# Two-layer HGRN2 and convolution trunk on eight cores: paired last feed-forward chunks in PSUM, new norm places, whole-head score matmuls

**Profiler page.** The page is one execution under the profiler, slowest core; times in us unless marked ns, Lnnn a source line. Parts: engine busy times, 40 slices in busy tenths (PEclk is TensorE's granted clock), DMA queues, the critical chain, the costliest instruction groups (busy, mean ns, idle before and its releaser), DMA issues.

```text
span 1814.0 us, 32085 instructions; the slowest of 8 cores (1804.7 to 1814.0 us)
## 1 busy us (share of the span) xinstructions
PE 1665.2 (92%) x10649; PEld 987.9 (54%) x10649; DVE 1224.3 (67%) x2010; ACT 718.9 (40%) x1370; POOL 325.1 (18%) x235
## 2 busy tenths in 40 slices
PE   5799999959899999999879999998798999999994
PEld 4577777735444444444556676776443444444442
DVE  2577777638666555669867777775586656565788
ACT  3466666633121111123366666765421211111232
POOL 2111221200261000003402222112004500000044
PEclk9999999979999999999988999999899999999996
DMA  9920000444235330252140000006333412220022
GB/s 168 180 87 1 1 1 2 66 87 118 39 60 84 47 47 7 40 72 46 23 84 1 1 1 13 1 1 103 84 101 59 70 36 47 47 47 1 1 84 115
DMA packets 83067, 94.12 MB, mean 52 GB/s; under 512 B 2592, under 2 KB 67160, under 8 KB 82908
## 3 DMA queue, kind: packets, MB, share of 16 engines
q0 software_dynamic: 41728, 52.43, 19.4%
q1 hardware_dynamic: 41180, 39.63, 7.0%
HBM read 126.51 MB, written 17.97 MB: 80 GB/s over the span
## 4 chain that ended last, share of the span: by engine, by line
PE 79%; DVE 7%; issue 5%; DMA 4%; ACT 3%; POOL 2%; DVEq 0%; POOLq 0%; another core or an unknown queue 0%; ACTq 0%; SPq 0%
PE ps L567 25%; PE ps L544 25%; PE ps L431 14%; PE ps L511 4%; PE ps L439 3%; DMA WIN<-w_in 3%; DMA S0f<-sh 2%; PE ps L421 1%; PE ps L520 1%; PE ps L462 1%; DVE R L997 1%; PE ps L464 1%; DVE Bt L1042 1%; POOL GG L1365 1%; DVE E L1026 1%
## 5 line engine op out<-in xcount | busy, mean ns | idle before, releaser
L544 PE MATMUL ps<-XT,F 128*128 128x512 bf16 (+1 forms) x2560 | 496.3, 352 | 31.2 <-ACT XT L858 31.2
L567 PE MATMUL ps<-F,HID 128*128 128x512 bf16 x2176 | 491.5, 383 | 30.8 <-DVE R L1273 26.2
L949 ACT ACTIVATE SQ<-ps 128x512 f32<-128x512 f32 (+1 forms) x320 | 170.4, 533 | 721.1 <-PE ps L544 707.7
L1294 DVE SCALAR_TENSOR_TENSOR HID<-ps,SQ 128x512 bf16<-128x512 f32 (+1 forms) x320 | 194.8, 609 | 296.9 <-ACT SQ L949 295.5
L431 PE MATMUL ps<-XTc,WIN 128*128 128x256 bf16 (+1 forms) x3456 | 380.9, 269 | 14.9 <-DMA WIN<-w_in 13.8
L544 PEld LDWEIGHTS ps<-XT,F 128*128 128x128 bf16 x2560 | 233.1, 99 | 274.5 <-issue 39.9
L567 PEld LDWEIGHTS ps<-F,HID 128*128 128x128 bf16 x2176 | 212.5, 98 | 286.4 <-issue 42.1
L431 PEld LDWEIGHTS ps<-XTc,WIN 128*128 128x128 bf16 x3456 | 321.5, 99 | 58.5 <-issue 16.1
L1273 DVE TENSOR_TENSOR R<-ps,R 128x512 f32<-128x512 f32 x476 | 315.6, 687 | 47.6 <-PE ps L567 46.8
L511 PE MATMUL ps<-WOUT,MIX 128*128 128x512 bf16 x512 | 115.7, 384 | 10.2 <-ACT RST L795 6.8
L1388 POOL TENSOR_TENSOR R<-R,LNB 128x1024 f32<-128x1024 f32 x32 | 80.4, 2530 | 206.9 <-ACT R L850 170.9
(11 more groups left out here) (136 smaller groups left out, 1549.0 us busy)
## 6 DMA issues: line engine op xcount, KB each, us to landing
F<-w_ff POOLq DMA_DIRECT2D x32, 1024.0 KB, 14.3
WIN<-w_in POOLq DMA_DIRECT2D x14, 1024.0 KB, 17.5
R<-xp SPq DMA_DIRECT2D x16, 512.0 KB, 10.1
S0f<-sh SPq DMA_DIRECT2D x32, 256.0 KB, 3.0
hs<-S0f SPq DMA_DIRECT2D x32, 256.0 KB, 2.5
yp<-R SPq DMA_DIRECT2D x16, 512.0 KB, 2.7
WOUT<-w_out POOLq DMA_DIRECT2D x2, 2048.0 KB, 47.9
LNG<-ln_g SPq DMA_DIRECT2D x4, 512.0 KB, 5.7
```

The source lines that it names most:

```text
L544: ins = pe.matmul(ps[t.bank][:, 0:128 * k], lhsT=F1[f][:, dk, fc * 128:(fc + 1) * 128], rhs=XT[b][:, dk, 0:128 * k], start=dk == 0, stop=d ...
L567: ins = pe.matmul(ps[t.bank][:, 0:512], lhsT=HID[u % 2][:, fk, j * 128:(j + 1) * 128], rhs=F2[f][:, fk, half * 512:(half + 1) * 512], star ...
L949: act.activation(out=SQ[fc % 2][:, 0:128 * k], in_=ps[t.bank][:, 0:128 * k], func=AF.Square).then_inc(sq_done, 1)
L1294: dve.scalar_tensor_tensor(out=HID[u % 2][:, fc, 0:128 * k], in0=ps[t.bank][:, 0:128 * k], scalar=0.0, in1=SQ[fc % 2][:, 0:128 * k], op0=A ...
```

**Timings so far.**

| | before |
|---|---|
| median of 2 runs | 1817.01 us (1816.48 to 1817.55) |
| the profiled execution, its own time | 1815.72 us |
| its span on the slowest core | 1814.0 us |
| spans of the 8 cores | 1804.7 to 1814.0 us |
| granted TensorE clock, mean per core | 0.96 |
| TensorE busy | 1665.2 us (92%) |
| VectorE busy | 1224.3 us (67%) |
| ScalarE busy | 718.9 us (40%) |
| GpSimd busy | 325.1 us (18%) |

**Task.**

```python
for l in range(2):                                   # x: (tokens, 1024)
    q, f, i, g, B, C, h = split(x @ w_in[l])         # seven blocks of 512
    # mixer A: 4 heads of 128, state 128x128, chunks of tokens
    scores = einsum('bthk,btshk,bshk->bhts', q, decay, k)   # decay is 0 where s > t
    o = scores @ v + (q * exp(b)) @ state
    S = exp(b_last) * S + (k * exp(b_last - b))^T @ v
    o = o * rsqrt(mean(o * o) + eps) * onorm_g * silu(g)
    # mixer B
    yc = B * conv3(C * h)
    x = layer_norm(ALPHA * x + concat(o, yc) @ w_out[l]) # ln1
    hid = square(relu(x @ w_ff1[l]))                     # 1024 -> 4096
    x = layer_norm(ALPHA * x + hid @ w_ff2[l])           # ln2
```

**Patch.**

1. Sample tile first in the last two chunks, and for chunks 6 and 7 one `ff_down` for both, eight matmuls into one PSUM bank, so one addition to `R` instead of two. `HID` gets a third buffer.
2. Second-norm statistics run right after a tile's last addition; shifts and scales have new places. The last four tiles of layer 0 get theirs inside s = 0 of layer 1, before `gate_products`. Tiles 13 to 15 of layer 1 are shifted one by one.
3. The load of sample state 1 is issued before the wait on `mixc_done`.
4. One 128x128 score matmul a head instead of 64 columns by 64 keys and 64 columns by 128 keys. The masked copy is unchanged.
5. Weight blocks WH, WB and WOUT of the next layer are loaded after the last `ff_down`; WH and WB were loaded after that of unit (6, 4). The first norm of tiles 14 and 15 moves from unit 0 to unit 1 on ScalarE.

```diff
-         + [(c, b) for b in range(5) for c in (6, 7)])
+         + [(c, b) for b in (4, 0, 1, 2, 3) for c in (6, 7)])
 NU = len(UNITS)
+
+PAIRS = NU - 10
 UNIT_AT = {u: m for m, u in enumerate(UNITS)}
 
 FBUF = (0, 1, 2, 0, 1, 0, 1, 2)
 FNTH = (1, 1, 1, 2, 2, 3, 3, 2)
 FUSES = (3, 3, 2)
+
+
+
+SHIFT_AT = {PAIRS + 3: (NPT,), PAIRS + 5: (0, 1), PAIRS + 6: (2, 3), PAIRS + 7: (4, 5), PAIRS + 8: (6, 7),
+            PAIRS + 9: (8, 9, 10, 11)}
+NORM_AT = {m: (tiles[0], len(tiles)) for m, tiles in SHIFT_AT.items()}
+
+
+def down_after(m):
+
+    if m <= PAIRS:
+        return m - 1 if m > 0 else None
+    return m - 1 if (m - PAIRS) % 2 == 0 else None
+
+
+def hid_of(m):
+
+    if m < PAIRS:
+        return m % 2, m - 2
+    return (m - PAIRS + 2) % 3, (None, PAIRS - 2, PAIRS - 1)[m - PAIRS] if m < PAIRS + 3 else m - 3
...
-                    t.take("f2", (l, c, t0 + j, half), 8, 12)
+                    t.take("f2", (l, c, t0 + j, half), 8 if c < 7 else 16, 12)
...
-    HID = [at("HID%d" % k, [128, 4, 512], BF16, eb0 + 4096 * k) for k in range(2)]
+    HID = [at("HID%d" % k, [128, 4, 512], BF16, o) for k, o in enumerate((eb0, eb0 + 4096, u0))]
...
+    def n2(l, i):
+
+        return l * NT + (1 if i == NPT else i + 2)
+
     def f2_end(l, c, b):
 
         t0, k = FBLOCKS[b]
-        return f2_mm, T["f2", l, c, t0 + k - 1, 1].nth
+        return f2_mm, T["f2", l, 7 if c > 5 else c, t0 + k - 1, 1].nth
...
-                    if s < LAST:
-                        pe.matmul(ps[t.bank][0:64, o:o + 64], lhsT=KT[:, h, c:c + 64], rhs=QT[:, h, c:c + 64],
-                                  start=True, stop=True)
-                        ins = pe.matmul(ps[t.bank][:, o + 64:o + 128], lhsT=KT[:, h, c:c + 128],
-                                        rhs=QT[:, h, c + 64:c + 128], start=True, stop=True)
-                    else:
-                        ins = pe.matmul(ps[t.bank][:, o:o + 128], lhsT=KT[:, h, c:c + 128], rhs=QT[:, h, c:c + 128],
-                                        start=True, stop=True)
+                    ins = pe.matmul(ps[t.bank][:, o:o + 128], lhsT=KT[:, h, c:c + 128], rhs=QT[:, h, c:c + 128],
+                                    start=True, stop=True)
...
             def ff_down(l, m):
                 c, b = UNITS[m]
                 t0, k = FBLOCKS[b]
-                u = nU(l, m)
-                f = FBUF[c]
-                pe.wait_ge(f2_ld[f], 16 * nF(l, c))
-                pe.wait_ge(hid_done, 4 * u + 4)
+                units = (m,) if m < PAIRS else (m - 1, m)
+                for u in units:
+                    pe.wait_ge(f2_ld[FBUF[UNITS[u][0]]], 16 * nF(l, UNITS[u][0]))
+                pe.wait_ge(hid_done, 4 * nU(l, m) + 4)
                 for j in range(k):
                     for half in range(2):
                         t = T["f2", l, c, t0 + j, half]
                         fresh(t)
-                        for fk in range(4):
-                            ins = pe.matmul(ps[t.bank][:, 0:512], lhsT=HID[u % 2][:, fk, j * 128:(j + 1) * 128],
-                                            rhs=F2[f][:, fk, half * 512:(half + 1) * 512], start=fk == 0, stop=fk == 3)
+                        for u in units:
+                            f, hid = FBUF[UNITS[u][0]], HID[hid_of(u)[0]]
+                            for fk in range(4):
+                                ins = pe.matmul(ps[t.bank][:, 0:512], lhsT=hid[:, fk, j * 128:(j + 1) * 128],
+                                                rhs=F2[f][:, fk, half * 512:(half + 1) * 512],
+                                                start=u == units[0] and fk == 0, stop=u == m and fk == 3)
...
-                    if m > 0:
-                        ff_down(l, m - 1)
+                    if down_after(m) is not None:
+                        ff_down(l, down_after(m))
...
-            def second_norm(l, b):
-                t0, k = FBLOCKS[b]
-                rstd(t0, k, (mv2_done, nT(l, t0 + k - 1)))
+            def second_norm(l, t0, k):
+                rstd(t0, k, (mv2_done, n2(l, t0 + k - 1)))
                 for i in range(t0, t0 + k):
-                    act.wait_ge(shift2_done, nT(l, i))
+                    act.wait_ge(shift2_done, n2(l, i))
                     act.activation(out=R[:, i, :], in_=R[:, i, :], func=AF.Copy,
                                    scale=RSTD[:, i:i + 1]).then_inc(scl_done, 1)
...
+                    elif l > 0:
+                        second_norm(l - 1, 12, 4)
...
-                    if l > 0 and s == 0:
-                        second_norm(l - 1, 3)
-                        second_norm(l - 1, 4)
...
-                    if m == 0:
+                    if m == 1:
                         first_norm(l, NPT - 2, 2)
...
-                    if m > 2 and UNITS[m - 3][0] == 7:
-                        second_norm(l, UNITS[m - 3][1])
+                    if m in NORM_AT:
+                        second_norm(l, *NORM_AT[m])
...
-                    elif l == 0:
+                    elif l > 0:
+                        for k in range(12, NPT):
+                            second_shift(l - 1, k)
+                    else:
...
-                    if l > 0 and s == 0:
-                        for k in range(12, 16):
-                            second_shift(l - 1, k)
-                        second_statistics(l - 1, NPT)
-                        second_shift(l - 1, NPT)
...
-                            if c == 7:
-                                dve.wait_ge(facc_done, T["f2", l, 6, i, half].nth)
...
+                        if c == 7:
+                            second_statistics(l, i)
+                            if l == DEPTH - 1 and 12 < i < NPT:
+                                second_shift(l, i - 1)
...
-                        if fc == 0 and m >= 2:
-                            dve.wait_ge(*f2_end(l, *UNITS[m - 2]))
+                        if fc == 0 and m >= 2 and past is not None:
+                            dve.wait_ge(*f2_end(l, *UNITS[past]))
+                        if fc == 0 and m == PAIRS:
+
+                            for k in (2, 3):
+                                dve.wait_ge(hs_st[k], 16 * 4 * (l + 1))
...
-                        if counted is not None:
-                            second_statistics(l, counted + fc)
-                        if shifted is not None:
-                            second_shift(l, shifted + fc)
-                    if m == 0:
-                        for i in (NPT - 2, NPT - 1):
-                            first_statistics(l, i)
-                        for i in (NPT - 2, NPT - 1):
-                            first_shift(l, i)
+                        if m == 0 and fc > 1:
+                            first_statistics(l, NPT - 4 + fc)
+                        if m == 1 and fc < 2:
+                            first_shift(l, NPT - 2 + fc)
+                        if m in SHIFT_AT:
+                            n = len(SHIFT_AT[m])
+                            if fc * n % 4 == 0:
+                                second_shift(l, SHIFT_AT[m][fc * n // 4])
...
-                    pool.wait_ge(*f2_end(l, 6, 4))
+                    pool.wait_ge(*f2_end(l, 7, 3))
                     load_win(l + 1, WH)
                     load_win(l + 1, WB)
-                    pool.wait_ge(*f2_end(l, 7, 4))
                     load_wout(l + 1)
...
                 sp.wait_ge(sb_done, nC(l, NPT - 1))
                 load_state(0)
+                sp.wait_ge(hp_st, 16 * (l + 1))
+                load_state(1)
                 sp.wait_ge(mixc_done, nP(l, LAST, 1))
                 load_state(2)
                 load_state(3)
-                sp.wait_ge(hp_st, 16 * (l + 1))
-                load_state(1)
```

More of the change, by code:

```diff
@@ L177, in plan_banks @@
                 xt(l + 1, 0)
-            if m > 0:
-                f2(m - 1)
+            if down_after(m) is not None:
+                f2(down_after(m))
         f2(NU - 1)
@@ L414, in x_transposes @@
                     else:
-                        pe.wait_ge(ln2_done, nT(l - 1, i))
+                        pe.wait_ge(ln2_done, n2(l - 1, i))
                     for half in range(2):
@@ L968, in act_program @@
                         ff_transposed(l, 4, range(8))
-                    if m > 2 and UNITS[m - 3][0] == 7:
-                        second_norm(l, UNITS[m - 3][1])
+                    if m in NORM_AT:
+                        second_norm(l, *NORM_AT[m])
                     if m == NU - 1 and l + 1 < DEPTH:
                         x_transposed(l + 1, 0)
-            second_norm(DEPTH - 1, 3)
-            second_norm(DEPTH - 1, 4)
+            for i in range(12, NPT):
+                second_norm(DEPTH - 1, i, 1)
         @block.vector
@@ L1154, in second_shift @@
                 dve.wait_ge(lng_ld, 16 * (2 * l + 2))
-                dve.wait_ge(mv2_done, nT(l, i))
+                dve.wait_ge(mv2_done, n2(l, i))
                 shift(i, shift2_done)
@@ L1283, in dve_program @@
                     u = nU(l, m)
```

(51 more changed lines are left out.)

**Forecast.** The prediction took TensorE to bound the kernel, busy for 1665.2 of 1814.0 us. Score matmuls 34, state load 25 and seams 17 summed to 76 us less, so 1741 us, range 1722 to 1768.

**Effect.** Faster: a run takes 6.1% less time than it did.

The changed kernel takes 1704.18 us against 1817.46 us; the ratio is 0.9387 with a 95% interval of 0.934 to 0.9435, so 111 us less (103 to 120); the medians differ by 113 us. The forecast was 1741 us with a range of 1722 to 1768: the sign was right, the size too small by 37 us. The profiled execution took 1703.71 us, its slowest core spans 1702.2 us.

The account below looks back on a forecast made before the run.

Parts of the forecast that it names:

- stage ends, tail, norms and paired sums: Ends of stages and of the kernel: 15 us over both layers plus 8 us, less 6 us back; net 17 us.
- the state load: Start of both feed-forward stages: sample state 1 loaded before the weights removes stalls of 16.06 and 13.33 us; 25 us net.
- a new wait on the next two states: Feed-forward stages: a new wait on sample states 2 and 3 takes 4 us back from 29 us.
- The score term: Mixer score matmuls: 27.9 + 26.2 us falls to about 13 us; about 40 us removed, 34 counted because VectorE may take some back.
- The seams: Stage ends and kernel end: stalls, slow matmuls and final norms shrink, less 6 us for later loads and shifts; net 17 us.
- the sample block at the stage ends: Each stage's end: the sample unit leaves stalls of 4.07, 4.00 and 3.10 us and slow matmuls; some 15 us over both layers.
- The tail: After the last matmul: 19.8 us of norms and stores become 12 with statistics tile by tile, 8 us less.
- the moved norms and the later weight loads: Later loads of WH and WB and the shifts inside the first mixer pair cost 6 us back.
- The paired PSUM sums: 68 VectorE additions saved, 0.69 us each, give nothing by themselves under a TensorE that is 100% busy.

**Why the prediction was right on the direction and 37 us short.**

The change took 111 us off the kernel by the ratio (113 by the medians, from 1817.46 to 1704.18 us), in four parts, of which the early load of one sample state is the largest (35 us), ahead of the stage ends and norms (about 33), the score matmuls (21) and GpSimd's wait (20). The table has the forecast of each and what was measured: for the first three with that edit alone in the old kernel, for the last as the difference between the whole change and a kernel with the other three.

| part | forecast, us | measured, us |
|---|---|---|
| second sample state loaded before the weights | 25 | 35 |
| GpSimd waits for the sample tile's shift | not named | 20 |
| one score matmul a head | 34 | 21 |
| stage ends, tail, norms and paired sums | 17 | about 33 |
| sum | 76 | 109 |

- **The largest part is the state load, and its mechanism was as forecast.** ScalarE waited 18.84 us for the second sample state behind 2 MB of weights, and TensorE 16.06 us in turn. With only the order of that load changed the kernel took 1778.83 us instead of 1814.20. The term was mis-sized by 10 us: 4 us were set against it for a new wait on the next two states, which measured 0.24 us in layer 0, and no time was counted for the clock, while the two feed-forward stages gained 18.5 and 17.2 us where TensorE's waits for ScalarE's transposed copies had been 16.3 and 15.4 us on the same core, about 1 us of each being left.
- **The step that failed is one that was not there: the wait of GpSimd.** The forecast took the gain to be TensorE time removed and stalls removed at the seams, that is where stages begin and end, and so put the stalls inside the feed-forward stages at nothing. In each layer VectorE's shift of the sample tile stood 9.8 us instead of 1.3 beside four back-to-back additions of GpSimd, and TensorE waited 9.05 us. The changed kernel makes GpSimd wait for that shift first. This one-line wait alone, in the old kernel, took it from 1814.20 to 1793.75 us; without that line the changed kernel took 1723.72 us instead of 1704.18. The row was on the page: TensorE idle 26.2 us before `ff_down` for VectorE, of which the stage ends explained 8. The Trainium skill, SBUF — State Buffer, section "Who interferes with whom", says that a VectorE instruction with two SBUF inputs contends with a GpSimd instruction that reads SBUF, and that the order of issue decides which of two contending instructions blocks. The trace agrees on the pair and the order (`R` and `LNG` against `R` and `LNB`, GpSimd 0.5 us earlier, 9.81 us for the shift), and shows the block lasting through four GpSimd instructions of 2.3 us, not through the one that was under way.
- **The score term was read from the wrong column.** 40 us were to go, less 6 that VectorE might take back. Taking 54.1 us for 256 small matmuls added the busy times of two groups that alternate, and so counted their overlap twice. On the timeline a tile's eight matmuls take 1.04 us and four whole ones 0.22 us: 26 us for 32 tiles. With that edit alone the kernel took 1793.16 us, 21 us less; that VectorE would take some back was right, as TensorE's waits in the mixer stage of layer 1 grew by 7.5 us. The Trainium skill, TensorEngine Tiling (Array Packing), section "Key Properties", says that a change of tiling mode drains the array. The rows fit that: matmuls that alternate between 64 and 128 columns of weights start 0.14 us apart, and 128x128 ones in another place of the same stage 0.055 us apart. That the change of mode is the cause is not shown: no run here keeps the small form without the alternation.
- **The seams gave more, and one sign was wrong: 33 us where 17 were forecast.** 15 us were forecast for the sample block at the stage ends; against a kernel with the first three parts of the table alone, the whole change gains 9.3 and 7.4 us in the two feed-forward stages. The tail was forecast 8 us shorter and is 5 us shorter. But 6 us were put against the change for the moved norms and the later weight loads, and the mixer stage of layer 1 became 11.5 us shorter instead. The later loads cost nothing that a wait shows: TensorE waited for no weights in that stage. Of those 11.5 us, 6 belong to the norms' new place: with them put back the stage took 340.1 us instead of 333.8. The other 5 were not run apart.
- **The paired PSUM sums** were forecast to give nothing by themselves under a TensorE that is always busy. They were not run apart from the sample block's new place, so that step stays open; VectorE is busy 59 us less (39 of it the additions saved, 22 the blocked shifts), and what the two gave together shows in the 17 us of the stage ends and in part of the tail and of the next mixer stage.

The main cause of the miss is thus an overlooked stall of 9 us in each layer with its clock loss, 20 us in all, shown by the edit that removes it and by the one that brings it back. The rest is two terms too small by 10 and 16 us and one too large by 13; together these make 33 of the 37 us, and the remaining 4 lie within the interval of the ratio.

**What to carry to other kernels.**

When one instruction of a group has a maximum far over its median (9.8 us against 1.3), look what GpSimd does at that moment, and move the GpSimd work behind it. Add up the waits of a group one by one before naming which of them a change removes: 26.2 us of waits with 8 explained leaves the larger part unread. Read the cost of short matmuls from the distance of their starts on the timeline, not from the busy times of groups that interleave, and put a small load that an in-order engine waits for ahead of the large ones.

**What the runs showed of the hardware.**

- A VectorE instruction blocked by GpSimd can stay blocked through a chain: 9.81 us over four GpSimd additions of 2.3 us each. It is not confined to that place. In layer 1 of the kernel before, one second-norm bias of GpSimd in each of five mixer pairs stretched VectorE's `GG`, `Bt` product from 0.69 to 2.68 us, and after each of the five TensorE waited 1.8 to 2.0 us before the scores:

```profile
1043.57 2.35 POOL L1388 TENSOR_TENSOR R<-R,LNB 128x1024 f32<-128x1024 f32 x1
1043.79 2.68 DVE L1042 TENSOR_TENSOR Bt<-GG,Bt 128x512 f32<-128x512 f32 x1 [0.19 <-POOL GG L1365]
...
1050.23 0.19 PE L462 MATMUL ps<-QT,KT 128*64 128x64 bf16 x1 [1.82 <-DVE R L987]
```

The changed kernel still has four of each (7.3 us of waits). Removing them was not tried, so that the block causes these waits is argued from the order in time and the matching counts.

- A stall of TensorE can cost more than its length. Without the two stalls of 9.05 us the stages were shorter by 11.6 and 7.0 us in the old kernel on the profiled cores (the 7.0 beside a wait for the sample states that was 2.7 us longer; 12.3 and 11.4 us on core 2 of both), and by 10.5 and 10.8 us in the changed one. After the stall in layer 0 of the old kernel the granted clock was 0.82 over 9.4 us and then 1.00, and in the changed kernel with the stall back twelve matmuls of 512 columns took 5.28 us after it, where full rate needs about 2.8 us. Over the whole change the mean granted clock went from 0.96 to 0.99.
